# Late modulation rows made in the output projection, combine with layer norm and transposes in one stage, first product tile in passes

## The diff under test

1. The first stage makes only the first three of the six modulation rows, six chunks. Four go through TensorE as before; two are summed over the eight row blocks on VectorE and then over partitions by one product with ones.
2. The other three rows are made in the output projection: 48 loads of 256 KB with four buffers, summed on VectorE between the evictions, summed over partitions by TensorE between the token tiles, and kept in SBUF; the later stages read them there.
3. Combine, the second layer norm and the transposes become one stage. All 16 gathers have their own buffers, ScalarE takes the weighting and the normalisation, and the gain and bias are applied in feature order when the transposes leave PSUM.
4. The first tile of each normed product runs in passes (high by high, low weight by high, then high weight by low activations), with the weight split in one part for each product; the squares have eight buffers and come after the high halves, and the sum of squares goes through TensorE in the second tile.

```diff
+        w = s.sb("w", [P, 6, KT, NW])
...
+            for j in (0, 4, 1, 5, 2, 3):
+                sp.dma_start(w[:, j], wv[:, :, j * NW:(j + 1) * NW]).then_inc(w_in[j], 16)
+            sp.wait_ge(mod_done, 6)
+            sp.dma_start(mod_dram, mod[0:1, 2 * D:3 * D]).then_inc(kept, 16)
             sp.wait_ge(kept, 16)
 
...
-            act.dma_start(x[:], I["x"][0].rearrange("(t p) d -> p t d", p=P)).then_inc(x_in, 16)
             act.wait_ge(c_in, 16)
             act.activation(cact[:], ccol[:], ACT.Silu).then_inc(act_c, 1)
+            act.dma_start(x[:], I["x"][0].rearrange("(t p) d -> p t d", p=P)).then_inc(x_in, 16)
+            for n, j in enumerate((0, 1, 2, 3, 4, 5)):
+                act.wait_ge(acc_ready, n + 1)
+                act.copy(mod[:, j * NW:(j + 1) * NW], acc[:, j]).then_inc(mod_done, 1)
             act.wait_ge(x_in, 16)
 
         @block.gpsimd
...
+            for j in range(6):
+                if j < EARLY:
+                    pe.wait_ge(w_in[j], 16)
                     for k in range(KT):
-                        mm = pe.matmul(acc[:, j], crep[:, k], w[:, j, k], start=(k == 0), stop=False)
-                    mm.then_inc(w_free, 1)
-                    pe.matmul(acc[:, j], ones[:], bias[:, bass.ds(i * (SL * NW) + j * NW, NW)],
-                              start=False, stop=True).then_inc(acc_ready, 1)
+                        pe.matmul(acc[:, j], crep[:, k], w[:, j, k], start=(k == 0), stop=False)
+                else:
+                    pe.wait_ge(summed, j - EARLY + 1)
+                    pe.matmul(acc[:, j], M["ones"], sums[:, j - EARLY], start=True, stop=False)
+                pe.matmul(acc[:, j], ones[:], bias[:, j * NW:(j + 1) * NW], start=False, stop=True).then_inc(acc_ready, 1)
...
+            st = Steps(dve, chain)
+            dve.wait_ge(act_c, 1)
+            for j in range(EARLY, 6):
+                dve.wait_ge(w_in[j], 16)
+                st(dve.tensor_scalar(sums[:, j - EARLY], w[:, j, 0], cact[:, 0:1], None, ALU.mult))
+                for k in range(1, KT):
+                    ins = dve.scalar_tensor_tensor(out=sums[:, j - EARLY], in0=w[:, j, k], scalar=cact[:, k:k + 1], in1=sums[:, j - EARLY],
+                                                   op0=ALU.mult, op1=ALU.add)
+                    if k < KT - 1:
+                        st(ins)
+                ins.then_inc(summed, 1)
...
+        mw = s.sb("mod_w", [P, 4, NW])
+        sums, bias = s.sb("sums", [P, 2, NW]), late[0:1]
+        macc = s.ps("mod_acc", [P, 2, NW])
...
+            sp.dma_start(bias, I["b_mod"][:, 3 * D:]).then_inc(mod_b, 16)
+            for n in range(6 * KT):
+                if n >= 4:
+                    sp.wait_ge(pchain, n - 3)
+                j, k = n // KT, n % KT
+                sp.dma_start(mw[:, n % 4], I["w_mod"][0][k * P:(k + 1) * P, 3 * D + j * NW:3 * D + (j + 1) * NW]).then_inc(mw_in[n % 4], 16)
...
         def _(pe):
+            def modulate(j):
+                pe.wait_ge(pchain, (j + 1) * KT)
+                if j >= 2:
+                    pe.wait_ge(mod_sb, j - 1)
+                else:
+                    pe.wait_ge(mod_b, 16)
+                pe.matmul(macc[:, j % 2], M["ones"], sums[:, j % 2], start=True, stop=False)
+                pe.matmul(macc[:, j % 2], M["ones"][0:1], bias[:, j * NW:(j + 1) * NW], start=False, stop=True).then_inc(mod_ps, 1)
+
             for t in range(TT):
                 if t >= 2:
+                    modulate(t - 2)
                     pe.wait_ge(acc_free, t - 1)
...
+
+            def accumulate(t, k0, k1):
+                for k in range(k0, k1) if t < 6 else ():
+                    dve.wait_ge(mw_in[k % 4], 16 * (2 * t + k // 4 + 1))
+                    if k == 0:
+                        if t >= 2:
+                            dve.wait_ge(mod_ps, t - 1)
+                        ins = dve.tensor_scalar(sums[:, t % 2], mw[:, k], cact[:, 0:1], None, ALU.mult)
+                    else:
+                        ins = dve.scalar_tensor_tensor(out=sums[:, t % 2], in0=mw[:, k % 4], scalar=cact[:, k:k + 1], in1=sums[:, t % 2],
+                                                       op0=ALU.mult, op1=ALU.add)
+                    ins.then_inc(pchain, 1)
+                    dve.wait_ge(pchain, t * KT + k + 1)
+
             for t in range(TT):
+                accumulate(t, 0, 4)
                 dve.wait_ge(acc_ready, t + 1)
                 dve.scalar_tensor_tensor(out=tmp[:, t % 2], in0=gate[:], scalar=1.0, in1=acc[:, t % 2],
                                          op0=ALU.add, op1=ALU.mult).then_inc(acc_free, 1)
                 dve.wait_ge(acc_free, t + 1)
                 dve.scalar_tensor_tensor(out=v[:, t], in0=v[:, t], scalar=ALPHA, in1=tmp[:, t % 2],
                                          op0=ALU.mult, op1=ALU.add).then_inc(v_ready, 1)
+                accumulate(t, 4, 8)
+                if t >= 2:
+                    j = t - 2
+                    dve.wait_ge(mod_ps, j + 1)
+                    dve.tensor_copy(late[:, j * NW:(j + 1) * NW], macc[:, j % 2]).then_inc(mod_sb, 1)
...
-                    dve.scalar_tensor_tensor(out=h[:, t], in0=factor_rows[:], scalar=1.0, in1=v[:, t], op0=ALU.add,
+                    dve.scalar_tensor_tensor(out=h[:, t], in0=factor, scalar=1.0, in1=v[:, t], op0=ALU.add,
...
         @block.gpsimd
         def _(pool):
             for t in range(TT):
-                if t >= 2:
-                    pool.wait_ge(v_ready, t - 1)
                 for c, dst in ((0, a), (1, b)):
-                    pool.indirect_dma_start(out=dst[:, t % 2], out_offset=None, in_=y_dram, in_offset=bass.IndirectOffsetOnAxis(
-                        ap=dest[:, c * TT + t:c * TT + t + 1], axis=0)).then_inc(rows[t % 2], 16)
+                    pool.indirect_dma_start(out=dst[:, t], out_offset=None, in_=y_dram, in_offset=bass.IndirectOffsetOnAxis(
+                        ap=dest[:, c * TT + t:c * TT + t + 1], axis=0)).then_inc(rows[t], 16)
+
+        @block.scalar
+        def _(act):
+            def weigh(t):
+                act.wait_ge(rows[t], 32)
+                act.activation(a[:, t], a[:, t], ACT.Copy, scale=wts[:, t:t + 1]).then_inc(scaled, 1)
+
+            def spread(t):
+                act.wait_ge(mean_ready, t + 1)
+                act.activation(junk[:], v[:, t], ACT.Square, bias=nmean[:, t:t + 1], accum_out=ss[:, t:t + 1]).then_inc(ss_ready, 1)
+                act.wait_ge(var_ready, t + 1)
+                act.activation(rstd[:, t:t + 1], rstd[:, t:t + 1], ACT.Sqrt).then_inc(root, 1)
+
+            def normalise(t):
+                act.wait_ge(shift_ready, t + 1)
+                act.activation(v[:, t], v[:, t], ACT.Identity, bias=shift[:, t:t + 1], scale=rstd[:, t:t + 1]).then_inc(norm, 1)
+
+            def leave(half):
+                for k in range(0, KT, 2):
+                    act.wait_ge(ready, half * KT + k + 1)
+                    act.wait_ge(par, 32)
+                    act.activation(hT[:, k, half * NW:half * NW + NW], turned[:, k % 4], ACT.Identity, bias=bcol[:, k:k + 1],
+                                   scale=gcol[:, k:k + 1]).then_inc(took_a, 1)
+
+            weigh(0)
+            weigh(1)
+            for t in range(TT):
+                if t + 2 < TT:
+                    weigh(t + 2)
+                spread(t)
+                normalise(t)
+                if t == 4:
+                    leave(0)
+            leave(1)
+
+        @block.tensor
+        def _(pe):
+            for half in range(2):
+                pe.wait_ge(norm, 4 * half + 4)
+                for k in range(KT):
+                    g = half * KT + k
+                    if g >= 4:
+                        pe.wait_ge((took_a, took_d)[g % 2], (g - 4) // 2 + 1)
+                    for q in range(4):
+                        mm = pe.transpose(turned[:, g % 4, q * P:(q + 1) * P], v[:, 4 * half + q, k * P:(k + 1) * P], ident)
+                    mm.then_inc(ready, 1)
 
         @block.vector
         def _(dve):
             st = Steps(dve, chain)
+
+            def add(t):
+                j = t
+                dve.wait_ge(scaled, t + 1)
+                dve.scalar_tensor_tensor(out=a[:, j], in0=b[:, j], scalar=wts[:, TT + t:TT + t + 1], in1=a[:, j], op0=ALU.mult, op1=ALU.add).then_inc(gated, 1)
+                dve.wait_ge(gated, t + 1)
+                st(dve.scalar_tensor_tensor(out=a[:, j], in0=gate, scalar=1.0, in1=a[:, j], op0=ALU.add, op1=ALU.mult))
+                dve.scalar_tensor_tensor(out=v[:, t], in0=v[:, t], scalar=ALPHA, in1=a[:, j], op0=ALU.mult, op1=ALU.add,
+                                         accum_out=sm[:, t:t + 1]).then_inc(both, 1)
+                dve.wait_ge(both, t + 1)
+                dve.tensor_scalar(nmean[:, t:t + 1], sm[:, t:t + 1], -1.0 / D, None, ALU.mult).then_inc(mean_ready, 1)
+
+            def deviation(t):
+                dve.wait_ge(ss_ready, t + 1)
```

(149 more changed lines are left out.)

113 lines of the change are left out of this document (28 added, 85 removed).

## What the kernel has to compute

```python
c_act = jax.nn.silu(c)
mod = c_act @ w_mod[l] + b_mod[l]
sh1, sc1, gt1, sh2, sc2, gt2 = [m[:, None, :] for m in jnp.split(mod, 6, axis=-1)]
h = x * (1.0 + sc1) + sh1
y = hybrid_mixer(h, ..., w_out[l], cos, sin)
x = layer_norm(DEEPNORM_ALPHA * x + (1.0 + gt1) * y, ln1_g[l], ln1_b[l])
h = x * (1.0 + sc2) + sh2
y = hierarchical_moe(h, ...)
x = layer_norm(DEEPNORM_ALPHA * x + (1.0 + gt2) * y, ln2_g[l], ln2_b[l])

def rms_norm_2(x, g):
    y = xf * lax.rsqrt(jnp.mean(xf * xf, axis=-1, keepdims=True) + RMS_EPS)
    return (y * g.astype(jnp.float32)).astype(x.dtype)

def swiglu(x, w_gate, w_up, w_down):
    return (jax.nn.silu(x @ w_gate) * (x @ w_up)) @ w_down
```

## Baseline

| what | before |
|---|---|
| median time, us (3 runs, 4806.44 to 4811.49) | 4809.8 |
| profiled execution: its own time, us | 4810.43 |
| profiled execution: span, us | 4808.8 |
| PE busy, us (share) | 3843.8 (80%) |
| DVE busy, us (share) | 1502.9 (31%) |
| ACT busy, us (share) | 786.8 (16%) |
| POOL busy, us (share) | 894.4 (19%) |
| mean granted clock of PE | 0.9 |

### One profiled run, no edit

The page is one execution under the profiler, slowest core; times in us unless marked ns, Lnnn a source line. Parts: engine busy times, 40 slices in busy tenths (PEclk is TensorE's granted clock), DMA queues, the critical chain, the costliest instruction groups (busy, mean ns, idle before and its releaser), DMA issues. The chain is left out here.

```text
span 4808.8 us, 44411 instructions
## 1 busy us (share of the span) xinstructions
PE 3843.8 (80%) x17076; PEld 2838.9 (59%) x17076; DVE 1502.9 (31%) x2390; ACT 786.8 (16%) x1171; POOL 894.4 (19%) x539
## 2 busy tenths in 40 slices
PE   7795888654899279998961674999898799998976
PEld 3444677544444168887740442777665678887754
DVE  0114555542011541112237663222111131112244
ACT  0113333310111220001110111222101010001121
POOL 0001222011110122322311201100112223223320
PEclk9897999875899689999975887999999899999988
DMA  7115000110999421112120101000111211112111
GB/s 252 46 29 220 14 10 5 75 44 11 325 367 365 143 79 44 53 44 75 44 65 17 33 6 45 26 25 25 40 51 50 88 41 47 52 36 79 44 45 52
DMA packets 354702, 373.88 MB, mean 78 GB/s; under 512 B 63605, under 2 KB 292228, under 8 KB 354052
## 3 DMA queue, kind: packets, MB, share of 16 engines
q1 hardware_dynamic: 339126, 315.48, 20.7%
q0 software_dynamic: 9792, 35.55, 2.1%
q10 hardware_dynamic: 5648, 20.97, 1.1%
HBM read 304.63 MB, written 64.97 MB: 77 GB/s over the span
## 5 line engine op out<-in xcount | busy, mean ns | idle before, releaser
L2027 PE MATMUL ffn_in_acc<-uT_halves,ffn_in_w_high 128*128 128x512 f32 x1408 | 553.7, 393 | 45.1 <-POOL ffn_in_w_halves L2001 31.4
L2028 PE MATMUL ffn_in_acc<-hT_halves,ffn_in_w_high 128*128 128x512 f32 x1408 | 551.6, 392 | 0.0
L2031 PE MATMUL ffn_in_acc<-uT_halves,ffn_in_w_halves 128*128 128x512 f32 x1408 | 436.2, 391 | 0.0
L2027 PEld LDWEIGHTS ffn_in_acc<-uT_halves,ffn_in_w_high 128*128 128x128 f32 x1408 | 266.3, 189 | 104.6 <-POOL ffn_in_w_halves L2001 32.0
L2185 PE MATMUL ffn_out_acc<-uT_halves,ffn_out_w_high 128*128 128x512 f32 x704 | 278.4, 395 | 44.4 <-POOL ffn_out_w_halves L2140 29.7
L2028 PEld LDWEIGHTS ffn_in_acc<-hT_halves,ffn_in_w_high 128*128 128x128 f32 x1408 | 266.8, 189 | 55.7 <-issue 0.5
L2031 PEld LDWEIGHTS ffn_in_acc<-uT_halves,ffn_in_w_halves 128*128 128x128 f32 x1408 | 266.4, 189 | 55.8
L2077 DVE TENSOR_TENSOR ffn_in_sq<-ffn_in_acc,ffn_in_rms 128x1024 f32<-128x1024 f32 x44 | 53.9, 1224 | 743.2 <-PE ffn_in_acc L2031 743.1
L2186 PE MATMUL ffn_out_acc<-uT_halves,ffn_out_w_high 128*128 128x512 f32 x704 | 277.7, 394 | 0.0
L1524 PE MATMUL moe_gu<-moe_w_gate_up,moe_xT 128*128 128x512 f32 x512 | 227.4, 597 | 2.3 <-ACT moe_xT L1567 2.3
L1999 POOL CAST ffn_in_w_high<-ffn_in_w 128x2048 fp32r<-128x2048 f32 x44 | 85.0, 1931 | 731.3 <-DMA ffn_in_w<-in_ffn_w_up_dram 731.3
(11 more groups left out here) (624 smaller groups left out, 6854.2 us busy)
## 6 DMA issues: line engine op xcount, KB each, us to landing
moe_w_gate_up<-in_moe_w_gate_dram SPq DMA_DIRECT2D x32, 1024.0 KB, 7.6
moe_w_gate_up<-in_moe_w_up_dram SPq DMA_DIRECT2D x32, 1024.0 KB, 12.5
moe_w_down<-in_moe_w_down_dram SPq DMA_DIRECT2D x32, 1024.0 KB, 11.3
mod_w<-in_w_mod_dram SPq DMA_DIRECT2D x12, 2048.0 KB, 9.1
y_rows<-squares SPq DMA_DIRECT2D x6, 4096.0 KB, 33.4
ffn_in_w<-in_ffn_w_gate_dram SPq DMA_DIRECT2D x44, 512.0 KB
ffn_in_w<-in_ffn_w_up_dram SPq DMA_DIRECT2D x44, 512.0 KB
ffn_out_w<-in_ffn_w_down_dram SPq DMA_DIRECT2D x44, 512.0 KB
```

Source lines behind the costliest of these rows:

```text
L2027: pe.matmul(acc[:, j, q, cols], wh[:, j, k], high[:, kk, cols], start=(k == k0), stop=False)
L2028: pe.matmul(acc[:, j, q, cols], wh[:, j, k], low[0][:, kk, cols], start=False, stop=False)
L2031: mm = pe.matmul(acc[:, j, q, cols], wl[:, j, k], high[:, kk, cols], start=False, stop=(k == k0 + kg - 1))
```

## Expected

The prediction took a different last-ending chain as the bound in each of four changed places, with landing of loads for the first stage. Its terms, -50 + 16 - 40 - 34 = -108 us, gave 4702 us, range 4670 to 4740.

## Timing with the edit

New time over old: 0.9763, so faster.

The changed kernel takes 4696.33 us (median of 4, 4693.67 to 4696.84) beside 4810.18 us for the kernel before on the same chip: ratio 0.9763, 95% interval 0.9747 to 0.978. The profiled execution has a span of 4694.3 us.

What follows compares the result with a forecast made beforehand.

Steps and rivals of the forecast that it cites:

- The first stage: Modulation stage: landing of 16.8 MB at 260 to 350 GB/s ends near 65 us, stage near 77: 50 us less.
- The output projection: Six moved chunks add two float32 products each on TensorE, about 1.9 us together, plus 4 us for first weights: 16 us more.
- The 4 us added for the first loads: Output projection: 4 us added for the first weights that queue behind x.
- The feared serial loads: Output projection: 48 loads one at a time, 7.5 us each, last 360 us, not 110; kernel about 4940 us; slower given 0.02.
- Combine, layer norm and transposes: One joined stage: 5 us a tile and about 10 us for last transposes, 52 us instead of 92: 40 us less.
- The forecast of 5 us a tile: Joined combine stage: three VectorE passes of about 1.23 us and short steps with ScalarE make 5 us a tile.
- The feed-forward first tiles: First product tile of both feed-forward stages: earlier weight split and fewer waits inside give 12 us less in each.
- an earlier start: Feed-forward first tiles: half the weight split before the first pass and the low halves last give 8 us.
- fewer waits inside: Feed-forward first tiles: most of the 6.5 us of waits inside the tile would go.
- The last projection: Last projection stage: an estimated 10 us less, summed with the gains of the two feed-forward stages to 34 us.

## Looking back

### Why the total was right and three of its steps were not

**The main cause.** The kernel is 113.9 us faster for two kinds of reason: TensorE and VectorE have less work in stages that each of them bounds, and TensorE waits less at the starts of the two feed-forward stages. The largest part is the modulation rows. Their chunk of 512 columns cost TensorE 8.1 us of products; eight of the twelve are now summed on VectorE and cost TensorE 2.1 us each (4.2 us the last early one), six of the eight in the output projection. TensorE's busy time before the input projection fell from 115.7 to 60.8 us, and the time there from 147.65 to 91.93 us. The late chunks came back as 12.6 us of work and 12.3 us of time in the output projection. With all six rows back in the first stage, its old order of loads with them and everything else kept, the kernel took 4740.24 us, 43.9 us more. That agrees with 55.7 us won less 12.3 us spent. Next come the joined combine stage (37.3 us, with VectorE's busy time down from 67.5 to 40.0 us) and the first tiles of the two feed-forward stages (17.9 and 17.8 us, of which 14.7 and 15.2 are idle time of TensorE).

**The first stage: 50 us were predicted, 55.7 came.** The step took the landing of 16.8 MB as the limit, at an estimated 260 to 350 GB/s, near 65 us, and put the stage's end at 77. Both the rate and the limit were wrong. Between 26 and 52 us the DMA engines moved 10.05 MB at 386 GB/s, the last chunk was there by about 52 us, and the row was stored at 70.44 us. The trace of the kernel before already showed the rate; its DMA view from 13 to 25.6 us, when the first chunk starts:

```profile
DMA packets 1926, 5.05 MB, mean 401 GB/s; under 512 B 67, under 2 KB 67, under 8 KB 1925
```

From 8.5 us on it had moved 6.65 MB by then, and not the 4 MB that the lower rate was taken from. The limit is TensorE: a chunk of products follows the one before at 8.1 us. The store moved by 55.1 us: 48.6 are the time from the first chunk to the store (51.3 instead of 99.9 us), and 6.5 are the first chunk's start, 19.16 instead of 25.63 us. The step had no term for that. In both kernels with the old first stage x is issued before the weights and the first chunk starts at 25.63 and 26.26 us; in the two with the new one x is issued after the first weights and it starts at 19.16 and 20.35. No run changed the order of these loads alone. With all six chunks on TensorE, and none waiting for a load after the second, the store came at 72.65 us. So VectorE's share of the work is worth about 2 us. It would save 12.0 us of products, but its chunk is loaded ahead of TensorE's second one, which costs 5.1 us, and two stretches at the lower clock cost 2.6 and 2.1 us. The Trainium skill, page "DMA: Bandwidth & Descriptors", section "Where 436 GB/s comes from", puts the share of one core in the HBM's bandwidth at about 358 GB/s and says that it binds transfers from HBM to SBUF. This trace, of a program on one core, shows 386 GB/s over 26 us, and the measurement decides.

**The output projection: 16 us were predicted, 12.3 came.** The step priced TensorE's twelve small products at about 1.9 us a pair; a pair took 2.1 us, and the six are the cause. Issuing each pair twice made a tile 15.3 us instead of 13.2 and the stage 14.1 us longer, 12.6 of them by the pairs and about 1.7 by a stretch of 5 us at a granted clock of 0.66 in the last tile. The 48 loads and VectorE's 48 passes of 0.75 us fit beside the products: VectorE still waits 27.7 us for TensorE. The 4 us added for the first loads did not appear.

**The feared serial loads did not occur.** With four loads in flight, a 256 KB load landed 3.2 us after its issue (median), and VectorE waited 8.2 us in all for them.

**Combine, layer norm and transposes: 40 us were predicted, 37.3 came.** The forecast of 5 us a tile was good: a tile took 4.6 us. Its terms, eight tiles and 10 us for the last transposes, add to 50 us and not to the 52 that it used, and it had no term for the first four tiles' transposes: where they leave PSUM, the next tile starts 10.7 us after the one before (1585.31 to 1596.02), 6.1 us late. From VectorE's first pass to the last column it is 54.5 us. The gain divides as follows. With 16 gather buffers alone, in the three old stages, the combine stage lost 8.8 us, 8.0 of them its three waits for gathers. By difference the other 28.5 us are VectorE's work that went to ScalarE or into the move out of PSUM (the layer norm's three passes and the weighting of the first row, 27.5 us less busy time on VectorE) and the barriers. That difference was not split further, and the stage's time is itself uncertain by 2 us: in the run with doubled products it took 61.2 us instead of 63.6 with the same code.

**The feed-forward first tiles: 12 us each were predicted, 17.9 and 17.8 came, and the reasoning failed.** The step added two gains, an earlier start (8 us) and fewer waits inside. The start moved by 8.1 us as forecast (first product 5.8 us after the stage's start instead of 13.9). But with the split in parts alone, in the old order of products, TensorE started 4 us earlier and the tile still ended after 47.5 us beside 48.2; the kernel's ratio was 0.9998 (0.9988 to 1.0007). An early start is worth nothing while each block of products needs VectorE's low half of its own activations.

The change removes that in two ways, and no run separates them. The first is the order in passes: high by high and low weight by high need no low halves, so TensorE works through 64 products while VectorE makes them. The second is the order of the other engines: ScalarE makes all eight high halves before the first square, with eight buffers for the squares, and VectorE makes all eight low halves before it sums. From the changed kernel:

```profile
1623.67 6.31 PE L2124 MATMUL ffn_in_acc<-uT_halves,ffn_in_w_high 128*128 128x512 f32 x16 [7.52 <-POOL ffn_in_w_high L2106]
...
1629.53 9.65 DVE L2204 SCALAR_TENSOR_TENSOR hT_halves<-hT,ffn_in_gain,uT_halves 128x1024 fp32r<-128x1024 f32 x8 [12.54 <-ACT aT L2190]
```

The tile then runs with no wait inside, 24.5 us from its first product to its end instead of 34.3. In the old order products also ran about 0.43 us instead of 0.23 us apart for a while after the two waits of 2.3 and 4.2 us, at a granted clock of 0.51. An estimate from these rows: block by block, the first product would have had to wait for the first low half, at about 1630.8 us, 7 us after the 1623.67 of the passes; after that a low half every 1.2 us keeps up with a block of six products every 1.4 us. So the passes may be worth about 7 of the 17.9 us, and the rest may come from the low halves made in one go. That the passes alone make the gain is not shown.

**One reason why the low halves were late** is visible before the change. The first copy of a square took 4.98 us on VectorE while GpSimd split weights, and a sum took 5.55 us, where the next sums took 1.21 us:

```profile
1709.94 4.98 DVE L2066 COPY ffn_in_total<-ffn_in_sq 128x1024 f32<-128x1024 f32 x1
1714.84 1.27 DVE L2063 SCALAR_TENSOR_TENSOR hT_halves<-hT,ffn_in_gain,uT_halves 128x1024 fp32r<-128x1024 f32 x1
1716.04 1.21 DVE L2069 TENSOR_TENSOR ffn_in_total<-ffn_in_total,ffn_in_sq 128x1024 f32<-128x1024 f32 x1
...
1724.67 5.55 DVE L2069 TENSOR_TENSOR ffn_in_total<-ffn_in_total,ffn_in_sq 128x1024 f32<-128x1024 f32 x1
```

The Trainium skill, page "GPSIMD Engine Reference", section "Specifications", says that GpSimd shares its SBUF interfaces with VectorE and contends with VectorE instructions that use two ports or have two SBUF inputs. The trace agrees: the slow ones overlap GpSimd's subtractions of 5.3 and 5.4 us. In the first feed-forward stage of the changed kernel both splits of the first tile are over before VectorE begins its low halves, and these eight run in 9.65 us. No run took the overlap away by itself, so its share stays open.

**The last projection: 10 us less were predicted, and it became 3.0 us slower.** Here the forecast missed the direction too. It took the waits of TensorE at the start of the first tile as the price, as in the feed-forward stages. But this stage's first tiles are short, and the start of its third tile is bound by the chain from the sum of squares over root and reciprocal to the first eviction. TensorE now ends the first tile 20.6 us after the issue of the second tile's weight load, instead of 30.9. It then waits 3.8 us for the sum of squares and 4.8 us for the first tile's eviction. The first eviction comes 43.6 us after the same issue instead of 41.5, so the time won before it is lost.

That chain did not get shorter, because VectorE begins later. It waits for the first square before its first low half, and ScalarE now makes all eight high halves before that square. Before, then after:

```profile
4621.37 1.28 DVE L2063 SCALAR_TENSOR_TENSOR uT_halves<-hT,ple_gain,uh 128x1024 fp32r<-128x1024 f32 x1 [5.05 <-ACT ple_sq L2049]
```

```profile
4512.01 9.65 DVE L2204 SCALAR_TENSOR_TENSOR uT_halves<-hT,ple_gain,uh 128x1024 fp32r<-128x1024 f32 x8 [12.58 <-ACT squares_ple L2190]
```

VectorE's first low half starts 10.1 us after that issue instead of 2.7. Its low halves and sums then take 21.1 us instead of 24.1, so the sum is ready 31.2 us after the issue instead of 26.8. Before, TensorE asked for it only at 30.7 us, at the end of its first tile, so the delay shows as 2.1 us at the eviction. And TensorE leaves the second wait at the lower clock: the granted clock is 0.85 from 4549 to 4566 us (0.50, the level of 1.2 GHz, up to 4554 us), where the kernel before had 1.00 in the like stretch. The third tile starts 49.0 us after the stage's start instead of 48.0 and ends 66.0 us after it instead of 62.9.

Without the 6.55 us reciprocal in this stage alone, the stage was 7.2 us shorter and the second wait was gone, which shows that the chain is the limit. That VectorE's later begin is what cost the time is read from the rows; no run changed it alone.

**The sum.** The misses were +13 us in the last projection and -12 us in the feed-forward stages, -6 in the first stage, +3 in combine and -4 in the output projection. They cancel to 6 us. That the total came out so near is luck: the last projection's +13 and the feed-forward stages' -12 have different causes, so the total does not show that the steps were right.

### What to carry to other kernels

Before a gain is called hidden time, compare busy times: the largest part here is 42 us less work for TensorE, by sums on VectorE. When a stage is idle at its start, ask for each operand of the first products when it is ready, and order the products so that those with the latest operand come last. Making one operand earlier, while another is awaited block by block, gives nothing. Work that an early stage does for a late one is best moved under a stage whose bound engine it hardly uses; its price there is what it adds to that engine alone, here 2.1 us of TensorE for each chunk of 2 MB of weights, beside 8.1 us for the same chunk as products. Before a start is made earlier, look at the next wait: in a short stage a side chain, such as a norm, may set the pace and the gain turns into that wait.

### What the runs showed of the hardware that was not expected

Loads of weights and x together ran at 380 to 420 GB/s on one core for over 30 us, where 260 to 350 had been assumed. A wait of TensorE was paid a second time, in slower products behind it: eight block products that take 7.13 us took 9.68 after the wait of 6.47 us (granted clock 0.53 in their first 5.5 us), and the products for the sum of squares in the last projection took 3.38 us after a wait of 3.82 (granted clock 0.57), where they had taken 1.9 before (1.00). The clock also fell where TensorE had not waited: to 0.50 from 65.7 to 69.8 us, in the last small products of the first stage, which took 4.2 us instead of about 2.1. Single executions of the same unchanged stages differed by 7 us in sum, so small effects had to be read from their own stage.
